# adaLN gates computed as columns and spread through memory, in place of matmuls with a replicated operand

### What does this kernel compute?

```python
mod = silu(c) @ w_ada + b_ada                       # (B, 6*1024)
sh_m, sc_m, gt_m, sh_f, sc_f, gt_f = split(mod[:, None, :], 6, axis=-1)
h = modulate(rms_norm(x, g_pre_mix), sh_m, sc_m)
y = concat([fourier_mix(u_f, w_fourier), mla_attention(...)]) @ w_out
x = x + gt_m * rms_norm(y, g_post_mix)
h2 = modulate(rms_norm(x, g_pre_ffn), sh_f, sc_f)
x = x + gt_f * rms_norm(swiglu(h2, w_gate, w_up, w_down), g_post_ffn)
```

### What was edited?

The gates are computed as the shifts and scales are: 64 matmuls of two columns for each gate in place of 16 of 512. VectorE adds the bias to the columns and multiplies by the norm's gain on a tile of 128 x 8. SyncE's queue stores these to memory as a row of 1024 elements, waits for that, and reads the row back to all 128 partitions. The replicated vector, the spread bias and the spread gain go.

```diff
+ADA_NTH = {0: 1, 1: 2, 2: 3, 4: 4, 3: 5, 5: 6}
...
+    gate_d = nc.dram_tensor("gates", [2, D], F32, kind="Internal").ap()
...
+    gatec = T("gatec", [128, 2, 8], F32, o); o += 64
...
             if ci == 0:
                 e.wait_ge(v_fold, 4)
                 e.wait_ge(v_end, 5)
-                e.wait_ge(v_gsum, 2)
-                e.wait_ge(v_ada, 4)
+                e.wait_ge(v_ada, 5)
...
-                                e.wait_ge(v_gsum, 3)
                             if c == 0 and n == 0 and part == 1:
-                                e.wait_ge(v_gsum, 4)
+                                e.wait_ge(v_ada, 6)
...
         def ada_between(i):
-            for n, at in ADA_AT.items():
+            for n, at in (ADA_AT | GATE_AT).items():
                 if at <= i < at + 8:
+                    ring = {2: 2, 3: 1, 4: 0, 5: 2}[n]
                     if i == at:
-                        e.wait_ge(l_wa[2 if n == 2 else 1], 16)
-                        e.wait_ge(v_ada, n)
-                        if n == 3:
-                            e.wait_ge(v_gsum, 2)
-                    ada_cols(n, wring[2 if n == 2 else 1], [i - at])
-            for n, at in GATE_AT.items():
-                if at <= i < at + 8:
-                    nh = (i - at) // 4
-                    w = wring[0 if n == 4 else 2]
-                    if i == at:
-                        e.wait_ge(v_rep, 8)
-                        if n == 4:
-                            e.wait_ge(l_wa[0], 16)
-                        else:
-                            e.wait_ge(l_wa[2], 32)
+                        e.wait_ge(l_wa[ring], 32 if n == 5 else 16)
+                        e.wait_ge(v_ada, ADA_NTH[n] - 1)
+                        if n == 5:
                             e.wait_ge(v_pq, 17)
-                    if i == at + 4 and n == 4:
-                        e.wait_ge(v_ada, 3)
-                    for kc in (2 * ((i - at) % 4), 2 * ((i - at) % 4) + 1):
-                        m = e.matmul(pb(6 + nh), lhsT=sil_rep[:, kc, :], rhs=w[:, kc, nh * 512:(nh + 1) * 512], start=kc == 0, stop=kc == 7)
-                    if (i - at) % 4 == 3:
-                        m.then_inc(p_gate, 1)
+                    ada_cols(n, wring[ring], [i - at])
...
         def cols_of(i, b=7):
             j = ADA[i]
             cv = psum[:, b, 0:16].rearrange("p (n r) -> p n r", r=2)
-            e.wait_ge(p_ada, i + 1)
+            e.wait_ge(p_ada, ADA_NTH[i])
...
-        def replicate():
+        def clear():
             e.wait_ge(l_rq, 256)
             e.memset(prow[:], 0.0).then_inc(v_prow, 1)
-            for kc in range(8):
-                e.tensor_scalar(out=sil_rep[:, kc, :], in0=ones_bf[:], scalar1=sil_bf[:, kc, 0:1], scalar2=None, op0=ALU.mult).then_inc(v_rep, 1)
-
-        def gate(n, nh):
-            G = G1 if n == 4 else G2
-            sl = slice(nh * 512, (nh + 1) * 512)
-            k = (n - 4) * 2 + nh + 1
-            e.wait_ge(l_gate[n - 4], 48)
-            e.wait_ge(p_gate, k)
-            e.tensor_tensor(out=tmpb[nh][:], in0=pb(6 + nh), in1=tmpb[nh][:], op=ALU.add).then_inc(v_gsum, 1)
-            e.wait_ge(v_gsum, k)
-            e.tensor_tensor(out=G[:, sl], in0=tmpb[nh][:], in1=G[:, sl], op=ALU.mult).then_inc(v_gate, 1)
+
+        def gate(n):
+
+            cols_of(n)
+            e.wait_ge(v_ada, ADA_NTH[n])
+            e.tensor_tensor(out=gatec[:, n - 4, :], in0=modc[:, ADA[n], :, 0], in1=gcols[:, 2 * n - 7, :], op=ALU.mult).then_inc(v_gate, 1)
 
         def yscale(t):
             e.wait_ge(g_yrs, t + 1)
+            if t == 0:
+                e.wait_ge(l_gate[0], 16)
...
-                if i in (at + 3, at + 7):
-                    gate(n, (i - at) // 4)
+                if i == at + 7:
+                    gate(n)
...
             elif kind == "Z":
                 q = (n % 2) * 2
+                if n == 0:
+                    e.wait_ge(l_gate[1], 16)
...
-        for i, G, row in ((4, G1, 1), (5, G2, 3)):
-            j = ADA[i]
-            if i == 4:
-                e.wait_ge(v_br, 16)
-                e.wait_ge(v_kr, 5)
-                e.wait_ge(p_bq, 16)
-                e.wait_ge(a_xsq, 18)
-                e.wait_ge(v_kvn, 5)
-            else:
-                e.wait_ge(v_gate, 2)
-            for nh in range(2):
-                e.dma_start(out=tmpb[nh][:], in_=bada_d[j * 1024 + nh * 512:j * 1024 + (nh + 1) * 512].partition_broadcast(128)).then_inc(l_gate[i - 4], 16)
-            e.dma_start(out=G[:], in_=g4_d[row, :].partition_broadcast(128)).then_inc(l_gate[i - 4], 16)
+        def spread(k, G):
+
+            e.wait_ge(v_gate, k + 1)
+            e.dma_start(out=gate_d[k, :].rearrange("(c p) -> p c", p=128), in_=gatec[:, k, :], allow_slow_non_contiguous=True).then_inc(l_gcol, 16)
+            e.wait_ge(l_gcol, 16 * (k + 1))
+            e.dma_start(out=G[:], in_=gate_d[k, :].partition_broadcast(128)).then_inc(l_gate[k], 16)
+
+        e.wait_ge(v_br, 16)
+        e.wait_ge(v_kr, 5)
+        spread(0, G1)
         e.wait_ge(v_att, 1)
         e.dma_start(out=altt[:], in_=alt_d).then_inc(l_alt, 16)
         e.wait_ge(p_ch, 17)
         e.dma_start(out=tabs[:], in_=dft_d).then_inc(l_tab, 16)
+        spread(1, G2)
```

More of the change, by code:

```diff
@@ L219, in build @@
     ropet = [T("ropet%d" % i, [128, 2, 512], F32, R8 + i * 4 * KB) for i in range(2)]
-    tmpb = [T("tmpb%d" % i, [128, 512], F32, R3 + (30 - 2 * i) * KB) for i in range(2)]
     QTl = [T("QT%d" % g, [128, 8, 512], BF16, R2 + g * 8 * KB) for g in range(4)]
@@ L227, in build @@
     ofold = T("ofold", [128, 1024], F32, R3 + 24 * KB)
-    sil_rep = T("sil_rep", [128, 8, 128], BF16, R7 + 8 * KB)
     wst = [[T("wst0%d" % j, [128, 8, 512], BF16, R2 + j * 8 * KB) for j in range(2)],
@@ L366, in build @@
     l_out = [sem("l_out%d" % i) for i in range(2)]
-    c_ones, c_sil, v_rep, g_mhalf = sem("c_ones"), sem("c_sil"), sem("v_rep"), sem("g_mhalf")
-    p_ada, v_ada, v_acol, p_gate, v_gsum, v_gate = [sem(n) for n in ("p_ada", "v_ada", "v_acol", "p_gate", "v_gsum", "v_gate")]
+    c_ones, c_sil, g_mhalf = sem("c_ones"), sem("c_sil"), sem("g_mhalf")
+    p_ada, v_ada, v_acol, v_gate, l_gcol = [sem(n) for n in ("p_ada", "v_ada", "v_acol", "v_gate", "l_gcol")]
     v_wp, v_wpu, g_wpc, v_shb, p_bias, v_bias, g_wq, g_wkv = [sem(n) for n in ("v_wp", "v_wpu", "g_wpc", "v_shb", "p_bias", "v_bias", "g_wq", "g_wkv")]
@@ L1191, in ada_after @@
             for n, at in GATE_AT.items():
-                if i in (at + 3, at + 7):
-                    gate(n, (i - at) // 4)
+                if i == at + 7:
+                    gate(n)
         fold_ends()
         fold(0)
-        replicate()
+        clear()
         fold(1)
```

### What did one profiled run look like?

How to read it: one execution, slowest core, us unless ns; L and a number is a source line. 1 busy time by engine, 2 the same in 40 slices (tenths; PEclk the granted TensorE clock), 3 DMA queues, 4 the chain that set the end, 5 groups by cost and what they waited for, 6 DMA issues and landing times.

```text
span 979.9 us, 18296 instructions; the slowest of 8 cores (974.0 to 979.9 us)
## 1 busy us (share of the span) xinstructions
PE 891.8 (91%) x6519; PEld 447.5 (46%) x6519; DVE 332.8 (34%) x551; ACT 467.9 (48%) x639; POOL 185.6 (19%) x206
## 2 busy tenths in 40 slices
PE   1656888799999999999989999999999999999997
PEld 1323433465555555555534444444444444444443
DVE  1234675755333345444463412221112111111112
ACT  4046664788999999999834411111111111111111
POOL 3222321100000032222333211002232000000332
PEclk9967999999999999999999999999999999999999
DMA  9974914998000642233282999929433355530242
GB/s 174 161 200 140 203 41 62 158 136 199 2 1 2 137 102 60 72 88 87 73 144 87 142 149 132 163 37 162 122 111 104 44 67 70 79 44 1 86 120 96
DMA packets 55062, 99.37 MB, mean 101 GB/s; under 512 B 3376, under 2 KB 32560, under 8 KB 54848
## 3 DMA queue, kind: packets, MB, share of 16 engines
q0 software_dynamic: 37792, 46.47, 33.7%
q1 hardware_dynamic: 17184, 51.73, 18.1%
HBM read 125.58 MB, written 16.78 MB: 145 GB/s over the span
## 4 chain that ended last, share of the span: by engine, by line
PE 82%; DMA 6%; ACT 4%; issue 4%; DVE 2%; POOL 1%; DVEq 0%; ACTq 0%; POOLq 0%; SPq 0%
PE ps L785 16%; PE ps L772 15%; PE ps L767 15%; PE ps L556 13%; PE ps L712 6%; DMA wsh<-w_ada 5%; PE ps L451 5%; PE ps L667 3%; ACT PT L898 3%; PE ps L740 2%; PE ps L601 1%; PE ps L651 1%; PE ps L752 1%; DMA ropet<-rope 1%; PE ps L514 1%
## 5 line engine op out<-in xcount | busy, mean ns | idle before, releaser
L898 ACT ACTIVATE PT<-ps 128x1024 bf16<-128x1024 f32 x288 | 285.7, 1023 | 24.6 <-PE ps L556 14.0
L767 PE MATMUL ps<-h2T,wst 128*128 128x512 bf16 x704 | 166.3, 379 | 1.3 <-ACT sg L915 1.3
L772 PE MATMUL ps<-h2T,wst 128*128 128x512 bf16 x704 | 166.3, 379 | 0.2 <-DVE act L1240 0.2
L556 PE MATMUL ps<-QT,KT 96*128 96x512 bf16 x512 | 153.1, 380 | 8.4 <-ACT PT L898 3.7
L915 ACT ACTIVATE sg<-ps 128x512 f32<-128x512 f32 x88 | 52.5, 597 | 219.9 <-PE ps L767 219.9
L785 PE MATMUL ps<-wd,act 128*128 128x512 bf16 x704 | 152.3, 379 | 2.2 <-DVE act L1240 2.2
L712 PEld LDWEIGHTS ps<-Vt,PT 128*128 128x128 bf16 x2304 | 108.6, 97 | 68.0 <-issue 3.6
L1240 DVE TENSOR_TENSOR act<-sg,ps 128x512 bf16<-128x512 f32 x88 | 60.5, 687 | 219.0 <-PE ps L772 213.4
L712 PE MATMUL ps<-Vt,PT 128*128 128x65 bf16 x2304 | 117.3, 193 | 2.1 <-issue 1.3
L785 PEld LDWEIGHTS ps<-wd,act 128*128 128x128 bf16 x704 | 68.8, 98 | 85.7 <-issue 3.1
L772 PEld LDWEIGHTS ps<-h2T,wst 128*128 128x128 bf16 x704 | 68.8, 98 | 83.6 <-issue 0.7
(11 more groups left out here) (176 smaller groups left out, 744.8 us busy)
## 6 DMA issues: line engine op xcount, KB each, us to landing
wst<-w_gate POOLq DMA_DIRECT2D x10, 1024.0 KB, 13.1
wst<-w_up POOLq DMA_DIRECT2D x10, 1024.0 KB, 18.3
xst<-x SPq DMA_DIRECT2D x16, 512.0 KB, 7.0
wring<-w_ada POOLq DMA_DIRECT2D x4, 2048.0 KB, 20.7
p7x<-x SPq DMA_DIRECT2D x16, 512.0 KB, 5.5
x1s<-p7x SPq DMA_DIRECT2D x16, 512.0 KB, 3.7
p7x<-x1s SPq DMA_DIRECT2D x16, 512.0 KB, 5.0
out<-p7x SPq DMA_DIRECT2D x15, 512.0 KB, 3.6
```

What stands on the lines that cost most here:

```text
L556: m = e.matmul(pb(sb + j), lhsT=k_of(h, kt), rhs=QTl[tq][0:96, h, :], start=True, stop=True)
L767: m = e.matmul(pb(6), lhsT=wst[k % 2][0][:, kc, fi * 128:(fi + 1) * 128], rhs=h2T[:, kc, tok:tok + 512], start=kc == 0, stop=kc == 7)
L772: m = e.matmul(pb(7), lhsT=wst[k % 2][1][:, kc, fi * 128:(fi + 1) * 128], rhs=h2T[:, kc, tok:tok + 512], start=kc == 0, stop=kc == 7)
L898: e.activation(out=PT[i % 3][:], in_=pb2((i % 2) * 2), func=AF.Exp).then_inc(a_exp, 1)
```

### How long did it take before?

| quantity | value |
|---|---|
| time, median of 3 runs | 985.59 us (983.49 to 1067.58) |
| profiled execution: its time, its span | 981.43 us, 979.9 us |
| granted TensorE clock, mean of the profiled core | 0.978 |
| TensorE busy | 891.8 us, 91% |
| ScalarE busy | 467.9 us, 48% |
| VectorE busy | 332.8 us, 34% |
| exponential of an attention step (L898) | 288 times, 1023 ns each |
| shares of the chain that ended last | TensorE 82%, DMA 6%, ScalarE 4%, issue 4%, VectorE 2% |
| granted clock from 186.5 to 199.4 us | 0.77 |
| TensorE's longest wait for issue, 170 to 300 us | 3.03 us, ended at 194.71 us |
| first use of gate 1, of gate 2 | 344.4 us, 680.5 us |

### What was predicted before the run?

A 1023 ns exponential bounds each of the first 60 attention steps unless TensorE has more to do. Shorter gate steps (1.1 us) and a vanished 0.27 us wait sum to about 1.4 us less: 984.2 us, range 979.5 to 989.

### Faster or slower?

The edit cost 2.1% of the run time.

The kernel with the change takes 1005.61 us (median of 4 runs, 1004.34 to 1007.21), against 984.63 us for the kernel before in the same runs: a ratio of 1.0207, with a 95% interval of 1.0188 to 1.0227. It is slower by some 21 us, and the interval leaves open whether that is more than 2%. The ratio leaves out executions in a slower state of the chip, into which any kernel falls at times, so it is not quite the quotient of the two medians.

A forecast was written before the change was run, and what follows sets the result against it.

The forecast's parts named there:

- a saving of 1.4 us in TensorE's steps: First 60 of 288 attention steps: sixteen gate steps becoming column steps save 1.1 us, and a 0.27 us wait may go.
- their round trip through memory costs nothing by itself: Gates' store and read back: free by itself, since the first gate is used only at 344 us, the second at 680.
- The queue's slack of 1.3 us: DFT tables behind the gate's store: landed 245.4, used 246.7 us; shorter n = 5 gate steps eat 0.6 us.
- More instructions to fetch: TensorE: 96 more matmuls with weight loads; one more fetch might stop it 3 us with clock loss, giving about 989 us.
- The saving itself: Sixteen gate steps in the first 60 attention steps, once column steps, save 16 x 0.07 = 1.1 us.
- its column step of 1.04 us: Attention step with eight matmuls of two columns: 214.35 - 213.31 = 1.04 us, the exponential's own pace.
- The wait of 0.27 us before the columns of n = 3: May go, since VectorE finishes a gate with three operations on 8 elements in place of two on 512.

### Why was the prediction wrong?

The forecast was 984.2 us, range 979.5 to 989, from a saving of 1.4 us in TensorE's steps. Measured: 1005.61 us, 2.07% above the kernel before.

**The main cause.** Each gate is stored as 1024 separate elements of 4 bytes that lie side by side in one 4 KB row of memory. Each of the 128 partitions writes eight of them, 512 bytes apart, so that neighbours in memory come from different partitions. On the slowest core the first such store takes 35.3 us beside other loads and the second 18.4 us with hardly anything beside it. TensorE, ScalarE and VectorE lose time while it drains: TensorE is busy for 25.68 of the first store's 36 us, and for 7.67 of the last 15.70 us of the second. With each partition's eight elements put next to each other (32 contiguous bytes), and the rest of the change in place, the kernel took 981.53 us, 24.1 us less than with the stores as the change has them. With the first store so mended and the second left as it was, it took 991.42 us. So the second store costs 991.42 - 981.53 = 9.9 us, and the first, with the second in place, 1005.61 - 991.42 = 14.2 us; together they are more than the whole loss. Two such stores added to the kernel before, which nobody reads, made it as slow (1008.58 us).

**The step that failed: "their round trip through memory costs nothing by itself."** It was argued from the path: the gates are first used at 344 and 680 us, so nobody waits for them early. That holds for whoever waits for the gates. It leaves out that a transfer can hold up engines that don't wait for it. The prediction gave a store of 4-byte elements no price at all, and the trace of before had no such store to price it from. The runs put that price at 24.1 us for the two.

**The queue's slack of 1.3 us: nearly right that it held, wrong as the danger.** The forecast feared that the DFT tables, behind the first gate on SyncE's queue, would come late for the positions. On the slowest core they were issued later, at 248.8 us, because all steps came later, and they landed at 259.0 us, 0.7 us before their use at 259.7 us. On two other cores they were issued only when the first store had landed, and TensorE waited 0.2 and 0.6 us for them.

**More instructions to fetch: right place, wrong reason.** The forecast feared one more stop of 3 us for issue. From 176 to 320 us TensorE's waits for issue came to 10.0 to 15.1 us on the eight cores, where they were 0.4 to 4.8 us before. On the slowest core the three longest, of 1.73, 3.68 and 4.54 us, came while the first store was in flight, and the granted clock averaged 0.72 over that stretch. But the same instructions with 32-byte stores did not stop so: the waits for issue came to 1.3 to 5.2 us on the eight cores. The count of instructions is not the cause. The granted clock was lower with the stores as well: its mean over the kernel was 0.961 to 0.970 on the cores of the kernel after, 0.973 to 0.983 before, and 0.969 to 0.984 with 32-byte stores.

**The saving itself showed in the steps, and was forecast a little small.** A gate step fell from 1.11 to 1.01 us, which is 1.6 us over the sixteen steps where 1.1 us was forecast. The forecast took its column step of 1.04 us from one pair of steps. The eight such steps of n = 3 in the kernel before begin at 209.40 us, and the last of them is

```profile
216.37 0.34 PE L398 MATMUL ps<-sil_bf,wring 128*128 128x2 bf16 x8
```

so on the mean a step took (216.37 - 209.40) / 7 = 1.00 us. The wait of 0.27 us before the columns of n = 3 was expected to go; but with 32-byte stores TensorE waited 0.3 to 2.4 us for VectorE before the first gate's columns on four of the eight cores. As a whole the kernel with 32-byte stores is faster than the kernel before by 0.25% (0.12 to 0.37%), which is 1.2 to 3.6 us, where 1.4 us was forecast. Where the stores were still 4-byte but harmless (512 bytes apart, or to the chip), and the gates' tiles were filled from other rows, the gain was 0.33 and 0.31%.

**What stays open.** How the store reaches the engines is not settled. Under the first store TensorE waits for nothing that the profile shows; under the second ScalarE and VectorE start late at the same instant (266.02 and 265.99 us), although the scores that ScalarE needs were done 2 us earlier, and the profile names the releaser only as remote. That TensorE's signals, or the instructions, come through late would fit, and no run here separates the two. The distance below which such writes are slow was not tried either: side by side is slow, 512 bytes apart is not. Nor is it known whether 32 bytes per partition help by their size or by their number, since they make 128 writes of 1024.

It is also open how much of a store's time comes from the other cores, which make the same store at about the same point of their work. Of each two neighbouring cores (0 and 1, 2 and 3, and so on) one had a short second store and one a long one, from its issue to the next issue behind it: 11.5 to 15.0 us and 18.1 to 20.5 us in the kernel after, 9.0 to 10.1 us and 13.9 to 19.5 us where only the second store was in 4-byte elements. The slowest core, from which the times above are read, had a long one in both. No run here lets one core store alone.

The Trainium skill ("DMA: Bandwidth & Descriptors", section Specifications) says that transfers below 512 B make the DMA engines read, modify and write. If their size were the whole matter, all 4-byte stores would be slow alike; here the ones 512 bytes apart landed in 2.7 us in a free queue, so the measurement asks for nearness as well. The same page of the Trainium skill (section "Back-pressure in remote DMA") says, of transfers between cores, that stalled writes stall the other queues of their DMA engine too. The trace is in line with it for a store to memory: beside the first store the core's DMA engines moved 93 GB/s from 207 to 225 us, where they had moved 177 GB/s. That stalled writes are the reason is not shown.

### What carries over to other kernels?

Columns that hold a few values per partition should not go to memory as single 4-byte elements next to one another: let each partition write a contiguous run, and put the order right elsewhere (in the order of the weight columns that make the vector, say, which no run here tried). A transfer is not free because nobody waits for it early: two stores of 4 KB cost 9.9 and 14.2 us here, through engines that don't wait for them. The sign to look for is a store in an otherwise free queue whose completion comes long after its last packet.

### What did the runs show of the hardware that was not expected?

- With only the second store in 4-byte elements, 1040 packets were recorded within 2.7 us of its issue and it completed some 15 us after its issue, with the core's DMA engines' records silent for 12 us in between. The busy share of the DMA engines (0.00 in those 12 us) does not show such a store.
- The same 1024 elements, stored in a queue that was otherwise free, took 11.5 to 20.5 us side by side over the eight cores of the kernel after (18.8 us on the slowest, 278.73 - 259.95, to the next issue behind the wait), 2.5 to 3.6 us at 512 bytes apart (2.7 us on the slowest, 249.40 - 246.72) and 2.3 to 3.6 us to a tile on the chip.
- ScalarE, which doesn't use the store, stood for up to 6.86 us at a time on the slowest core where only the second store was in 4-byte elements, and started again about when the store completed (261.72 us against the next issue at 262.35 us). In the kernel after it stood three times during the second store, for 3.13, 3.95 and 3.30 us.
